# A decoder layer on one core: small work moved from VectorE to ScalarE, and another order of gelu and of the first gathers of the second tile

### Which function is being tuned?

```python
h = h + y @ w_mix_out                      # sparse attention and gMLP, merged
h = h + memory_cross_attention(rms_norm(h, g_xattn), rms_norm(mem, g_mem), w_xq, w_xkv, w_xo)
h = h + peer_ffn(rms_norm(h, g_peer), w_peer_q, peer_sub_keys, peer_u, peer_v)
return rms_norm(h, g_final)

# cross attention, 4 heads, 256 memory tokens
s = einsum('bshd,bmhd->bhsm', q, k) * XATTN_HEAD_DIM ** -0.5
o = einsum('bhsm,bmhd->bshd', softmax(s), v)

# peer_ffn, per chunk of 128 tokens: ec are 128 expert numbers a token, gc their softmax gates
u = peer_u[ec]
a = gelu(einsum('btd,bted->bte', xc, u))
out = einsum('bte,bted->btd', gc * a, peer_v[ec])
```

### Which lines change?

Four kinds of work go from VectorE to ScalarE: tile 0's weights (gelu times gate), the scaled probabilities `xpn` and the turned outputs `xoT` of the cross attention, and the copies of the values `vsw`. ScalarE makes the gelu and the weights of group G-1 at the start of group G, instead of the gelu of group G in its middle. GpSimd gathers the first six rows of tile 1 between the last gathers of tile 0, at a fixed place behind the first top-k of tile 1. The V1 buffers change places, so that the first of them no longer shares one with tile 0's rows, and the waits for tile 0's last dots and sums move behind the first gathers of V1.

```diff
-        V1 = [at(f"V1_{g}", [P, GE, D], 88.25 + 16 * g) for g in range(VG)]
+        V1 = [at(f"V1_{g}", [P, GE, D], kb) for g, kb in enumerate((104.25, 120.25, 88.25))]
...
 # GpSimd
+            picked = next((G + 2, n + 1) for G in range(ALL0) for n in range(4) if ("t1", 0) in BESIDE_DVE[G][n])
+            first_rows = [(g, j) for g in range(AHEAD) for j in range(GE)]
+
+            def rows_in_free_place(now):
+                if now == (picked[0] + picked[1] // 4, picked[1] % 4):
+                    for _ in range(GE + 2):
+                        u_row(*first_rows.pop(0))
+
             for G in range(ALL0 + 1):
...
                 for j in range(GE0):
                     if G < ALL0:
                         hd, k = divmod(G, NG0)
+                        rows_in_free_place((G, 2 * j))
                         at_least(pool, dots0_done, GE0 * (G - UG0) + j + 1)
                         gather(U0[G % UG0][:, j, :], peer_u, N1 + hd % 2, k * GE0 + j, u0_loaded[G % UG0])
                     if G:
                         hd, k = divmod(G - 1, NG0)
+                        rows_in_free_place((G, 2 * j + 1))
                         at_least(pool, row0_added, GE0 * (G - 1 - VG0) + j + 1)
                         gather(V0[:, (G - 1) % VG0, j, :], peer_v, N1 + hd % 2, k * GE0 + j, v0_loaded[(G - 1) % VG0])
...
-            for g in range(AHEAD):
-                for j in range(GE):
-                    if g == 1 and j == 2:
-                        pool.wait_ge(dots0_done, (ALL0 - 1) * GE0)
-                    u_row(g, j)
-            pool.wait_ge(dots0_done, ALL0 * GE0)
-            pool.wait_ge(row0_added, ALL0 * GE0)
+            for g, j in first_rows:
+                if (g, j) == (1, 2):
+                    pool.wait_ge(dots0_done, (ALL0 - 1) * GE0)
+                u_row(g, j)
             for g in range(NGRP):
                 for j in range(GE):
                     v_row(g, j)
+                    if (g, j) == (0, 0):
+                        pool.wait_ge(dots0_done, ALL0 * GE0)
+                    if (g, j) == (0, 2):
+                        pool.wait_ge(row0_added, ALL0 * GE0)
                     if g + AHEAD < NGRP:
                         u_row(g + AHEAD, j)
...
 # ScalarE
+                elif key == "vsw":
+                    free(act.activation(vsw[:, i, :, :].rearrange("p b n -> p (b n)"), need(act, it)[:, 0:256], ACT.Copy),
+                         it)
...
+                    if 1 <= i <= XH * n:
+                        f = i - 1
+                        u = unit_no(ch, f)
+                        act.wait_ge(xrec_ready, u)
+                        if f >= 2:
+                            need(act, ("xpt", ch, f - 2))
+                        act.activation(xpn[ch][:, f % 2, :], xp[ch][:, f % 2, :], ACT.Copy, scale=xst[:, 3, u - 1:u])\
+                           .then_inc(xp_ready, 1)
+                    if i >= 3 and (i - 3) % n == n - 1:
+                        hd = (i - 3) // n
+                        for c in range(2):
+                            src = need(act, ("xot", ch, hd, c))
+                            free(act.activation(xoT[ch][:, 2 * hd + c, :], src[:, 0:w], ACT.Copy), ("xot", ch, hd, c))
...
+            def gelus0(G):
+                e = G % NG0 * GE0
+                act.wait_ge(dots0_done, (G + 1) * GE0)
+                act.activation(gel[:, e:e + GE0], dot[:, e:e + GE0], ACT.Gelu).then_inc(gelu0_done, 1)
+                act.wait_ge(gate_ready, G // NG0 + 1)
+                act.wait_ge(gelu0_done, G + 1)
+                for j in range(GE0):
+                    act.activation(wgt[:, e + j:e + j + 1], gel[:, e + j:e + j + 1], ACT.Copy,
+                                   scale=gate[:, N1 + G // NG0 % 2, e + j:e + j + 1]).then_inc(w0_ready, 1)
+
             for G in range(ALL0):
                 hd, k = divmod(G, NG0)
-                e = k * GE0
+                if G:
+                    gelus0(G - 1)
                 if hd + 1 < PH and k == TOPK_AT + 2:
                     soft(hd + 1)
                 beside(BESIDE[G][0])
                 beside(BESIDE[G][1])
-                act.wait_ge(dots0_done, (G + 1) * GE0)
-                act.activation(gel[:, e:e + GE0], dot[:, e:e + GE0], ACT.Gelu).then_inc(gelu0_done, 1)
                 beside(BESIDE[G][2])
...
                 beside(BESIDE[G][3])
+
+            gelus0(ALL0 - 1)
...
 # VectorE
-                elif key == "vsw":
-                    free(dve.tensor_copy(vsw[:, i, :, :].rearrange("p b n -> p (b n)"), need(dve, it)[:, 0:256]), it)
...
-                        link.link(dve.reciprocal(xst[:, 3, u - 1:u], xst[:, 2, u - 1:u]))
-                        if f >= 2:
-                            need(dve, ("xpt", ch, f - 2))
-                        dve.tensor_scalar(xpn[ch][:, f % 2, :], xp[ch][:, f % 2, :], xst[:, 3, u - 1:u], None, ALU.mult)\
-                           .then_inc(xp_ready, 1)
-                    if i >= 3 and (i - 3) % n == n - 1:
-                        hd = (i - 3) // n
-                        for c in range(2):
-                            src = need(dve, ("xot", ch, hd, c))
-                            free(dve.tensor_copy(xoT[ch][:, 2 * hd + c, :], src[:, 0:w]), ("xot", ch, hd, c))
+                        dve.reciprocal(xst[:, 3, u - 1:u], xst[:, 2, u - 1:u]).then_inc(xrec_ready, 1)
...
-                    dve.wait_ge(w0_ready, G + 1)
+                    dve.wait_ge(w0_ready, GE0 * (G + 1))
...
-                if G >= LAG0:
-                    dve.wait_ge(gate_ready, (G - LAG0) // NG0 + 1)
-                    weigh0(G - LAG0)
```

More of the change, by code:

```diff
@@ L506, in hybrid_block @@
         xk_ready, xv_ready, xq_ready = sem("xk_ready"), sem("xv_ready"), sem("xq_ready")
+        xrec_ready = sem("xrec_ready")
         xnmax_ready, xexp_ready, xp_ready, xpt_ready, xo_ready, h2_ready = (
@@ L730, in take_picks @@
                 stand(pool, picks_taken, q + 1)
[L733 to L749, removed]
             def u_row(g, j):
@@ L766, in v_row @@
                 gather(V1[g % VG][:, j, :], peer_v, b % N1, k * GE + j, v1_loaded[g % VG])
-            for g in range(AHEAD):
-                for j in range(GE):
-                    if g == 1 and j == 2:
-                        pool.wait_ge(dots0_done, (ALL0 - 1) * GE0)
-                    u_row(g, j)
-            pool.wait_ge(dots0_done, ALL0 * GE0)
-            pool.wait_ge(row0_added, ALL0 * GE0)
+            picked = next((G + 2, n + 1) for G in range(ALL0) for n in range(4) if ("t1", 0) in BESIDE_DVE[G][n])
[4 more added lines that the diff above has]
+                        u_row(*first_rows.pop(0))
+            for G in range(ALL0 + 1):
+                if G < ALL0 and G % NG0 == 0:
+                    hd = G // NG0
+                    at_least(pool, row0_added, (hd - 1) * TOPK)
+                    take_picks(hd, N1 + hd % 2)
+                for j in range(GE0):
+                    if G < ALL0:
+                        hd, k = divmod(G, NG0)
+                        rows_in_free_place((G, 2 * j))
+                        at_least(pool, dots0_done, GE0 * (G - UG0) + j + 1)
+                        gather(U0[G % UG0][:, j, :], peer_u, N1 + hd % 2, k * GE0 + j, u0_loaded[G % UG0])
+                    if G:
+                        hd, k = divmod(G - 1, NG0)
+                        rows_in_free_place((G, 2 * j + 1))
+                        at_least(pool, row0_added, GE0 * (G - 1 - VG0) + j + 1)
+                        gather(V0[:, (G - 1) % VG0, j, :], peer_v, N1 + hd % 2, k * GE0 + j, v0_loaded[(G - 1) % VG0])
+            for g, j in first_rows:
+                if (g, j) == (1, 2):
+                    pool.wait_ge(dots0_done, (ALL0 - 1) * GE0)
+                u_row(g, j)
             for g in range(NGRP):
@@ L1755, in weigh @@
                 dve.tensor_tensor(wgt[:, es], gel[:, es], gate[:, slot, es], ALU.mult).then_inc(signal, 1)
[L1757 to L1760, removed]
             def add_row0(G, j):
```

### What does the profiler show before the change?

The page is one execution under the profiler, slowest core; times in us unless marked ns, Lnnn a source line. Parts: engine busy times, 40 slices in busy tenths (PEclk is TensorE's granted clock), DMA queues, the critical chain, the costliest instruction groups (busy, mean ns, idle before and its releaser), DMA issues.

```text
span 1967.7 us, 18827 instructions
## 1 busy us (share of the span) xinstructions
PE 1666.2 (85%) x5944; PEld 991.4 (50%) x5944; DVE 1226.0 (62%) x3103; ACT 521.3 (26%) x1229; POOL 1040.3 (53%) x1072
## 2 busy tenths in 40 slices
PE   8999979889999997888599999777778777777876
PEld 7789857566566676556244444323233333333332
DVE  1222136686887767667766565866667666776664
ACT  2241211133565103423122222322221222212221
POOL 0000023544443444336577776677777777777773
PEclk9999989989898998988889999899998989999889
DMA  9536456987775788677799999999999999999996
GB/s 388 199 148 257 150 211 255 361 282 267 240 263 187 280 348 296 234 259 253 272 420 420 419 420 420 402 420 419 419 420 420 419 420 419 420 419 420 420 420 246
DMA packets 165843, 656.89 MB, mean 334 GB/s; under 512 B 18672, under 2 KB 18928, under 8 KB 152944
## 3 DMA queue, kind: packets, MB, share of 16 engines
q0 software_dynamic: 147456, 536.94, 70.1%
q1 hardware_dynamic: 17136, 109.31, 14.2%
q10 hardware_dynamic: 1152, 9.44, 1.3%
HBM read 653.51 MB, written 2.10 MB: 333 GB/s over the span
## 4 chain that ended last, share of the span: by engine, by line
DMA 15%; POOL 11%; PE 11%; DVE 11%; issue 5%; ACT 1%; DVEq 0%; POOLq 0%; SPq 0%; ACTq 0%
DMA V<-peer_v_dram,row_no 10%; PE bank L1171 8%; POOL U L724 6%; POOL V L724 5%; DVE U L1750 5%; DMA U<-peer_u_dram,row_no 5%; PE bank L1121 2%; DMA pw<-peer_w_dram 0%; DVE hot L1713 0%; DVE hot L1715 0%; DVE sel L1717 0%; ACT diag L1370 0%; DVE h L1770 0%; DVE hi L1686 0%; DVE sc_rest L1679 0%
## 5 line engine op out<-in xcount | busy, mean ns | idle before, releaser
L1171 PE MATMUL bank<-V,diag 128*128 128x512 f32 x1520 | 732.9, 639 | 178.9 <-DMA V<-peer_v_dram,row_no 177.0
L724 POOL DMA_INDIRECT U<-peer_u_dram,row_no x512 | 524.5, 1024 | 339.4 <-DVE dot L1750 218.8
L724 POOL DMA_INDIRECT V<-peer_v_dram,row_no x512 | 502.3, 981 | 288.2 <-DVE h L1770 141.1
L1171 PEld LDWEIGHTS bank<-V,diag 128*128 128x128 f32 x1520 | 302.9, 204 | 596.5 <-issue 355.1
L1750 DVE CUSTOM_DVE_ANT_0 U<-U,bank 128x1024 f32<-128x1024 f32 x384 | 445.6, 1216 | 143.5 <-DMA U<-peer_u_dram,row_no 143.4
L817 PE MATMUL bank<-hnT,W 128*128 128x128 f32 (+1 forms) x960 | 229.5, 399 | 6.2 <-DMA W<-w_panels_dram 5.4
L817 PEld LDWEIGHTS bank<-hnT,W 128*128 128x128 f32 x960 | 153.3, 201 | 72.7 <-issue 18.5
L1750 DVE CUSTOM_DVE_ANT_0 U<-U,hp 128x1024 f32<-128x1024 f32 x128 | 155.8, 1219 | 22.3 <-DMA U<-peer_u_dram,row_no 22.1
L1770 DVE SCALAR_TENSOR_TENSOR h<-V,wgt,h 128x1024 f32<-128x1024 f32 x128 | 163.7, 1279 | 0.3
L1417 ACT ACTIVATE gel<-dot 128x4 f32<-128x4 f32 x96 | 19.6, 205 | 499.4 <-DVE dot L1750 499.4
L729 POOL COPY row_no<-eidx 128x16 uint32<-128x16 uint32 x32 | 9.3, 290 | 255.1 <-DVE eidx L1720 255.0
(11 more groups left out here) (215 smaller groups left out, 1847.0 us busy)
## 6 DMA issues: line engine op xcount, KB each, us to landing
W<-w_panels_dram SPq DMA_DIRECT2D x84, 1024.0 KB, 7.8
pw<-peer_w_dram SPq DMA_DIRECT2D x8, 1152.0 KB, 8.3
pw<-peer_w_dram ACTq DMA_DIRECT2D x8, 1152.0 KB, 8.7
U<-peer_u_dram,row_no POOLq DMA_INDIRECT x512, 8.0
V<-peer_v_dram,row_no POOLq DMA_INDIRECT x512, 8.1
h<-x_dram SPq DMA_DIRECT2D x7, 512.0 KB, 10.0
gain<-gains_dram SPq DMA_DIRECT2D x7, 512.0 KB, 12.8
out_dram<-hp SPq DMA_DIRECT2D x4, 512.0 KB, 6.3
```

The source lines that it names most:

```text
L724: pool.indirect_dma_start(dst, None, table, bass.IndirectOffsetOnAxis(ap=row_no[:, slot, e:e + 1], axis=0)).then_inc(signal, 16)
L1171: mm = pe.matmul(bank[:, OUT1[i] + n, :], diag1[:, g % 2, j, :], V1[g % VG][:, j, n * 512:(n + 1) * 512], start=(k == 0 and j == 0), stop= ...
```

### How long did it take before?

| | |
|---|---|
| time, median of 3 runs | 1961.87 us (1961.52 to 1964.13) |
| the profiled execution: time, span | 1969.42 us, 1967.7 us |
| PE, DVE, POOL, ACT busy | 85%, 62%, 53%, 26% of the span |
| mean DMA rate | 334 GB/s |
| gathers in all | 1024 issues, 536.94 MB |

### Did it help?

New time over old: 1.0076, so slower.

| | before | after |
|---|---|---|
| time, median | 1962.77 us | 1978.62 us |
| ratio, 95% interval | | 1.0076 (1.006 to 1.0092), 14.9 us |
| span of the profiled execution | 1967.7 us | 1977.5 us |
| VectorE busy | 1226.0 us | 1208.8 us |
| ScalarE busy | 521.3 us | 568.9 us |

The work that left VectorE took 17.2 us there; ScalarE is busy 47.6 us longer with it, 3.8 us of that in three more loads of function tables (146 for 143).

The account below looks back on a forecast made before the run. Gathers were taken to bound the kernel from about 970 us, TensorE mostly before; 6 us from TensorE's open time plus 2 us at the handover made 1961.9 - 8 = 1954 us, range 1940 to 1965.

Parts of the forecast that it names:

- ScalarE takes them: Before the gathers bind: VectorE sheds work estimated at 20 us in all; ScalarE, 64% busy at its fullest, takes it.
- little of that is on the path: Before about 970 us TensorE mostly sets the pace, so little of the 20 us VectorE sheds counts in the time.
- 6 us from places where TensorE stands: Before the handover: 6 us won of about 40 us open TensorE time, ScalarE's copies getting a group of slack.
- 2 us: Handover to tile 1: six rows go out near 951 us, winning 3 us; delayed values and last sum give back about 1.
- The last stretch bounded by gathers, its start alone moved: From about 970 us DMA queues are full, 417 GB/s from 1200 to 1600 us; the change only brings this forward.
- The strongest way to the other side: Tile 0: VectorE's sums stall on late weights, tile 0 ends some 6 us later, 1968 us; slower overall had chance 0.12.

### Why was the prediction wrong?

It forecast 1954 us, and the time was 1978.62. The main cause: the gelu and, above all, its weights, made on ScalarE, delay the exponentials of the attention of tiles 1 to 3; TensorE waits for them and then runs a spell at half clock. In the traces that attention (457 to 579 us after the first product; stretches given like this set the same products of two traces side by side) takes 12.2 us longer: TensorE stands 4.2 us more in it, and the larger rest is its clock, granted at 0.84 on average in place of 0.90. With gelu and weights put back as they were and all else of the change kept, the kernel took 1967.11 us, a ratio of 1.0015 to the kernel before where the whole change has 1.0076: 12.0 of 14.9 us.

1. **"ScalarE takes them", and "little of that is on the path": this step failed.** It took ScalarE's busy share (64% at its fullest) for room. What leaves VectorE was well sized (20 us forecast, 17.2 measured), but its price on ScalarE stands in the sum with nothing. In the attention the scores pass through ScalarE (exponential, copy of the turned probabilities) before TensorE can multiply them with the values, all in program order, and what stands in the queue ahead of an exponential delays it. One product of 0.16 us on VectorE became two instructions on ScalarE and a wait for the gelu, 0.58 us more from a group's gelu to the next exponential in the block that was read. With the weights alone back on VectorE the kernel took 1973.39 us (1.0040), 7.1 us less than with the whole change; with the gelu in the middle of its group the weights cost 14.7 us (1.0090 with them on ScalarE, 1.0015 with them on VectorE). With the weights on VectorE and two idle ScalarE instructions of the same size put in their place, it took 1977.38 us (1.0066). So it is ScalarE's time that costs, not a wait for its results; the intervals of 1.0040 and 1.0066 touch, but the trace with the idle work loses 15.4 us in the attention, and that without it 1.8. These two are the slowest and the fastest execution of their kernels, so the usual difference is smaller; the times of all runs put it at 5.1 us.

2. **The price was multiplied by the clock.** The prediction had no term for it. Four kernels had the two small instructions per group on ScalarE: the whole change, the one with the cross attention and the values put back, the one with the gelu in the middle, and the one with the idle instructions. In each of their traces TensorE has 10 us in the attention at a granted clock of 0.50 (1.2 GHz), 30 or 31 products where the kernel before makes 51 from 530 to 540 us, while it is busy without a pause. They lose 7.1 to 15.4 us in the attention, product for product. The four without them (the kernel before, the one with only the gathers, and the two with the weights back on VectorE) have no 10 us at 0.50 from 520 to 580 us. In the ten us ahead of the spell TensorE had stood 0.67 to 0.97 us, against 0.31 from 520 to 530 in the kernel before. But with the weights on VectorE and the gelu early it stood 1.04 us from 530 to 540, and the clock stayed at 1.00. Why one pause is followed by a spell and another is not, the runs don't say. There is one trace for each kernel; that the spell comes with the work in four of four and never without it speaks against chance of timing, which the times of 4 to 10 runs each exclude as a cause of the slowdown itself.

3. **"6 us from places where TensorE stands": not there.** ScalarE's wait for dots did fall from 185.6 to 71.7 us, as read, but that it held TensorE up was argued and not read, and it shows little where it was counted on: the stretch from 579 to 740 us gained 2.4 us, and with the weights on VectorE the early gelu (at the start of the next group, as changed) was 4.9 us slower than the one in the middle of its own group (1.0040 against 1.0015, whose intervals just meet). In the traces each of the four kernels with the early gelu loses 2.6 to 2.9 us from 814 to 950 us, and none of the others does. It saves time around 740 to 814 us, where the kernels with a gelu in the middle and the cross attention on ScalarE lose 7.6 and 7.8 us and those with an early one 1.

4. **The scaled probabilities, the turned outputs and the values cost too.** The prediction gave them no price. Put back on VectorE they give 7.3 us beside an early gelu (1.0076 against 1.0039) and 6.5 beside the old one (1.0015 against 0.9982). TensorE's wait for the scaled probabilities grew from 3.6 us to 12.6: each takes 0.50 us on ScalarE, where VectorE took 0.36, and stands behind the next exponential. Before:

```profile
PE bank L1085 <- DVE xpn L1657: 3.6, 2, 1.9
```

That wait is not shown to be the cost. Beside an early gelu, putting all three back makes the whole stretch from 740 to 950 us only 1.3 us shorter in the traces; 2.2 us come back before 457 us and 2.2 in the attention. With the gelu in its old place 7.8 us are lost from 740 to 814 us, where TensorE stands 3.6 us longer and its clock, 1.00 from 790 to 800 us in the trace of the kernel before, is 0.72 in these ten us. Which of the three pieces has which share wasn't tried, so the cause of these 7 us stays open.

5. **The handover: mechanism right, size too small.** The "2 us" measured 3.5 (1.6 to 5.5) with the gathers' change alone, ratio 0.9982; the products of the second tile come 5.8 us earlier in that trace. The six rows did not wait until 951 us, they went out from 946.41, right behind the picks and ahead of four of tile 0's values, and the DMA rate from 960 to 970 us rose from 316 to 401 GB/s.

6. **The last stretch bounded by gathers, its start alone moved: right.** It runs at 419 GB/s after and 417 before.

7. **The strongest way to the other side: right direction, wrong reason.** It had VectorE's sums wait for late weights and 1968 us. VectorE stood idle 0.2 us in all before 125 of its sums in the changed kernel:

```profile
L1796 DVE SCALAR_TENSOR_TENSOR h<-V,wgt,h 128x1024 f32<-128x1024 f32 x125 | 160.1, 1281 | 0.2
```

The exponentials waited, which share the queue with the weights.

The parts nearly add up: 11.2 us for gelu and weights (1.0039 against 0.9982), 6.5 for cross attention and values (1.0015 against 0.9982), less 3.5 for the gathers make 14.2, and 14.9 were measured.

### What carries over to other kernels?

A low busy share is no sign of room on an engine that serves a latency chain in order: look for what follows the new instruction in its queue, and whether the bounding engine waits for that. Price moved work at the new engine: here 17 us of VectorE became 48 us of ScalarE. And read the clock beside the waits: here the waits were the smaller part of what they cost. Where one change has several parts, run the part that costs no engine's time by itself: the gathers alone gained 3.5 us and were buried under 18 us of loss.

### What did the runs show of the hardware?

- A small ScalarE instruction with a scale from memory is nearly all fixed cost: 0.287 us for one column, 0.50 us for 256. The Trainium skill ("ScalarE: Activation LUTs", section "What ACT_TABLE_LOAD costs") gives 186 ns, 93 ns for a scale or bias read from memory and 0.833 ns a column, with 93 ns of overlap between neighbours. By that, as an estimate from these figures, one column is 280 ns and a pair 467: the trace agrees, with 287 and 480.
- A switch of function tables took 1.28 us, and the gelu began 1.30 us after its load began (523.17 to 524.47). The Trainium skill ("ScalarE: Activation LUTs", section "What ACT_TABLE_LOAD costs") adds a drain of about 1.38 us to each switch. The trace has none here, and the measurement decides.
- A copy with a scale needed no table load of its own: the weights stand at 524.76 us between the gelu (524.47) and the load for the exponential (525.26). The Trainium skill ("ScalarE: Activation LUTs", section "Table sets: the hidden batching unit") has cheap functions, copy among them, in every table set, and the trace agrees.
- Short pauses can be dear: over the 12 groups of the attention TensorE stood 4.2 us longer, and the stretch took 12.2 us longer; 5.9 us of that came on 50 products, most of them at 1.2 GHz.
